# Low weight parts split in halves at the seams, retention queries and memory queries in merged products, and a last row block finished in quarters, in a 1-core float32 layer stack

## Chip, core and metric

One core of a Trainium2 chip runs the whole program once. The metric is device time in microseconds (us), the median over runs. One further execution was taken by the hardware profiler, and every row below is of that execution.

## What is computed

The input x is 256 tokens by 1024 features in float32. In order:

```python
x = x + postnorm(retention(rmsnorm(x)))            # 4 heads, q and k 256 wide, v and gate 512 wide
x = x + postnorm(ffn_0(rmsnorm(x)))                # d_ff 2816, gated
k, v = shared_kv(rmsnorm(x))
x = x + postnorm(dilated_attention(x, k, v))
x = x + postnorm(ffn_1(rmsnorm(x)))
for l in range(2):                                 # hybrid mixer
    x = x + mixer_l(rmsnorm(x))                    # gated linear attention, conv, latent attention
    x = x + memory_attention_l(rmsnorm(x), mem)    # 4 heads, keys and values from 256 memory rows
out = rmsnorm(x) * gain
```

Each postnorm is weighed by a gain row of its own; in the retention, queries and keys pass a rotation (cosine and sine of the position) after their product.

## The kernel before

**Products in three parts.** Weights and activations are each held as a high part and a low part. A product is three matmuls into the same PSUM tile (high by high, high by low, low by high; the helper `product`, L650 to L652). `ahl` and `bhl` hold the normed activations in that form, turned, with the high part beside the low part.

**The weight stream.** All weights come in one stream of chunks of up to 128x2048 float32 (1 MB). SP (SyncE) loads them into `raw` (3 buffers). ScalarE (ACT) copies out the high part (`whi`, L1491) and VectorE (DVE) takes the difference as the low part (`wlo`, L2069); both have 3 buffers. TensorE (PE) waits on `lo_ready` before a chunk and gives `chunk_used` at its end. The order on each engine is written out by hand: every block calls `used`, `passed`, `catch_up` or `split_lo`, which set after how much other work the split of a chunk stands on the engine.

**Forms of a product on PE.** `features` puts weights as the stationary operand and runs three matmuls of 256 columns each per 128x128 weight tile (L650 to L652, `pair<-ahl,whi`). `tokens` has the activations stationary and weights moving, 512 columns. `up_tile` (L735) is the merged form: `wlo` by the high activations in 256 columns (L762, in other places L749), then `whi` by high and low activations side by side in 512 columns (L768, L752); the two halves of its result have to be summed afterwards by a reader. The retention's queries and keys and the memory queries use three-matmul forms; the feed-forward blocks use the merged one.

**Seams.** Where a block ends in a postnorm and the next begins, DVE runs `add_post`: it weighs the product by the gain (`weigh`, L2137, four of 128x512), adds the first 128 tokens to x (L2149), and the second 128 tokens in quarters of 256 columns (L2159). The norm factors come from POOL (GpSimd, L514). PE turns x into feature-major form by transposes (`turn_rows`, L886); ACT writes the high rows of the turned x (L1545), DVE the low rows (L2097), eight of each. There are four such seams: retention to ffn 0 (A), ffn 0 to dilated attention (B), dilated attention to ffn 1 (C), ffn 1 to mixer 0 (D). At each a low split of a whole chunk (L2069) stands on DVE in front of `add_post`. In A and C (`in_pairs`) the second 128 tokens are weighed after the first addition, in B and D before it. In mixer 0, `tokens` waits for two low rows at a time through `turned_lo`. `spread_rows` (L930) spreads the new norm factors over the partitions by PE and stands at the third of the places between matmuls of the first block of the mixer.

**Memory attention (twice).** The memory queries are one block of 512 columns in two chunks. PE goes over both chunks for the first half of the heads (signal `q_half`, ACT copies it at L1998), then over both again for the second half, with the scores of heads 0 and 1 (L1391) in the middle; ACT copies the second half (L2022). The softmax chain of a head is: largest score (DVE, L2757, L2758), exponential (ACT, L2006), reciprocal and scaling (DVE, L2772, L2776), turning by PE, copy (ACT, L2011), mixing with the values by PE (L1412).

**The end.** The last output product is added to x by DVE in `add_product`: the first 128 tokens whole (L2167), then each half of the second 128 tokens (L2170, L2175). `final_gain` stands between these two: it waits for the final gain row (`gain_in`) and multiplies one half by it (L2181). The gain row is loaded by POOL (L556) once the last head of the memory attention is mixed, since its buffer `gain_row` holds the memory values until then:

```python
pool.wait_ge(mixed, mix_base(DEPTH - 1) + MEM_H)
load_gain(4)
```

ACT squares and sums x (L2047, L2049, L2051), POOL makes the norm factors (L514), DVE (L2803, L2806, L2808) and ACT (L2054) scale, and SP (L498) and ACT (L2056) store.

## Time and profile before

| | us |
|---|---|
| runs | 1208.84, 1209.09, 1210.03 |
| median of the runs | 1209.09 |
| the profiled execution's own time | 1209.77 |
| its span, first to last instruction | 1208.0 |
| PE matmuls busy | 1196.6 (99% of the span) |
| PE weight loads busy | 1061.2 (88%) |
| DVE busy | 862.9 (71%) |
| ACT busy | 704.8 (58%) |
| POOL busy | 146.6 (12%) |
| mean DMA rate | 177 GB/s |

Busy time of PE is modelled at its ends, so it can't be read as idle-free work; what an instruction costs is read from the distance between two starts. The mean granted clock of TensorE is 0.999 of full speed (2.4 GHz). In a row of the timeline the first number is the start in us from the span's start, the second how long it took (or how long the group took, where "x8" or the like stands at the end), and what stands in brackets is the engine's idle time ahead of it and what ended it.

### The profile page before, as it was taken

Reading aid. Unit: us, or ns where it says so; the run is one execution under the profiler, and the core shown is the slowest. Engines: PE = TensorE matmul, PEld = TensorE weight load, DVE = VectorE, ACT = ScalarE, POOL = GpSimd, SP = SyncE. Lnnn points to the kernel's source line nnn. Section 1 sums busy time; section 2 is a strip of 40 time slices with the busy share of each in tenths; the row PEclk is TensorE's granted clock in tenths of the full one; section 3 lists DMA queues with packets and bytes.
Section 4 is the critical chain, followed back from the end, with each engine's and each line's share of the span. In section 5 each row is a group of like instructions: output and inputs, shape, how many; then the busy total and the mean of one; then the engine's idle time right before and its main releaser. Section 6 shows DMA issues by size and latency. Waiting matters only on the chain.

```text
span 1208.0 us, 19263 instructions
## 1 busy us (share of the span) xinstructions
PE 1196.6 (99%) x7614; PEld 1061.2 (88%) x7614; DVE 862.9 (71%) x1262; ACT 704.8 (58%) x1044; POOL 146.6 (12%) x185
## 2 busy tenths in 40 slices
PE   9999999999999999999999999999999999999997
PEld 8888888888888989999988888888899898999896
DVE  5566666876677898888887877677766567566665
ACT  6443345755566755555556765556676557566554
POOL 1000001200000100000000310430201511001500
PEclk9999999999999999999999999999999999999999
DMA  9644434755554644444444765654454453453331
GB/s 369 247 166 176 174 139 160 249 206 195 188 196 143 238 156 163 162 163 165 163 164 157 273 209 175 207 178 156 137 195 140 141 209 112 145 185 140 135 140 53
DMA packets 32711, 213.48 MB, mean 177 GB/s; under 512 B 3745, under 2 KB 4018, under 8 KB 11634
## 3 DMA queue, kind: packets, MB, share of 16 engines
q1 hardware_dynamic: 30546, 202.12, 48.0%
q0 software_dynamic: 1936, 9.90, 2.1%
q8 instruction: 60, 0.98, 0.3%
q10 hardware_dynamic: 144, 0.26, 0.1%
q14 instruction: 25, 0.20, 0.0%
HBM read 211.23 MB, written 1.05 MB: 176 GB/s over the span
## 4 chain that ended last, share of the span: by engine, by line
PE 97%; DVE 1%; ACT 1%; issue 1%; DMA 0%; POOL 0%; SPq 0%; ACTq 0%; DVEq 0%; POOLq 0%
PE pair L768 18%; PE pair L650 16%; PE pair L652 15%; PE pair L651 15%; PE pair L762 10%; PE bank L650 3%; PE bank L652 3%; PE bank L651 3%; PE bank L1059 1%; PE bank L886 1%; PE pair L752 1%; PE bank L1068 1%; PE bank L1081 1%; PE bank L1412 1%; PE bank L1391 1%
## 5 line engine op out<-in xcount | busy, mean ns | idle before, releaser
L2069 DVE TENSOR_TENSOR wlo<-raw,whi 128x2048 fp32r<-128x2048 f32 (+3 forms) x197 | 427.5, 2176 | 146.4 <-ACT whi L1491 145.6
L1491 ACT ACTIVATE whi<-raw 128x2048 fp32r<-128x2048 f32 (+3 forms) x197 | 358.2, 1821 | 169.5 <-PE pair L652 141.7
L768 PE MATMUL pair<-ahl,whi 128*128 128x512 f32 x832 | 208.8, 391 | 0.0
L768 PEld LDWEIGHTS pair<-ahl,whi 128*128 128x128 f32 x832 | 153.1, 188 | 29.5
L650 PE MATMUL pair<-whi,bhl 128*128 128x512 f32 (+3 forms) x416 | 150.7, 362 | 0.1
L652 PE MATMUL pair<-whi,bhl 128*128 128x512 f32 (+3 forms) x416 | 146.0, 351 | 0.0
L651 PE MATMUL pair<-wlo,bhl 128*128 128x512 f32 (+3 forms) x416 | 145.8, 351 | 0.0
L762 PE MATMUL pair<-ahl,wlo 128*128 128x256 f32 x832 | 115.2, 282 | 0.0
L762 PEld LDWEIGHTS pair<-ahl,wlo 128*128 128x128 f32 x832 | 110.6, 191 | 3.8
L650 PE MATMUL pair<-whi,ahl 128*128 128x512 f32 (+3 forms) x288 | 109.1, 379 | 0.9 <-DVE ahl L2097 0.9
L650 PE MATMUL pair<-ahl,whi 128*128 128x256 f32 x364 | 105.8, 291 | 0.5 <-issue 0.5
L652 PE MATMUL pair<-whi,ahl 128*128 128x512 f32 (+3 forms) x288 | 106.1, 368 | 0.0
L651 PE MATMUL pair<-wlo,ahl 128*128 128x512 f32 (+3 forms) x288 | 106.0, 368 | 0.0
L651 PE MATMUL pair<-ahl,whi 128*128 128x256 f32 x364 | 103.0, 283 | 0.0
L652 PE MATMUL pair<-ahl,wlo 128*128 128x256 f32 x364 | 103.0, 283 | 0.0
L650 PEld LDWEIGHTS pair<-whi,bhl 128*128 128x128 f32 x416 | 78.4, 188 | 9.6 <-issue 1.5
L652 PEld LDWEIGHTS pair<-whi,bhl 128*128 128x128 f32 x416 | 78.3, 188 | 7.6
L651 PEld LDWEIGHTS pair<-wlo,bhl 128*128 128x128 f32 x416 | 78.4, 189 | 7.4 <-issue 0.2
L650 PEld LDWEIGHTS pair<-ahl,whi 128*128 128x128 f32 x364 | 69.9, 192 | 1.9 <-issue 1.3
L651 PEld LDWEIGHTS pair<-ahl,whi 128*128 128x128 f32 x364 | 69.9, 192 | 0.2
L652 PEld LDWEIGHTS pair<-ahl,wlo 128*128 128x128 f32 x364 | 69.8, 192 | 0.0
L650 PE MATMUL bank<-whi,bhl 128*128 128x512 f32 x176 | 68.8, 391 | 0.0
(340 smaller groups left out, 1959.9 us busy)
## 6 DMA issues: line engine op xcount, KB each, us to landing
raw<-wstream_d SPq DMA_DIRECT2D x159, 1024.0 KB, 4.8
raw<-wstream_d SPq DMA_DIRECT2D x26, 768.0 KB, 4.3
arena<-mem_cols_d POOLq DMA_DIRECT2D x5, 1024.0 KB, 6.6
raw<-wstream_d SPq DMA_DIRECT2D x4, 832.0 KB, 5.8
raw<-wstream_d SPq DMA_DIRECT2D x4, 800.0 KB, 4.6
raw<-wstream_d SPq DMA_DIRECT2D x6, 512.0 KB, 3.8
gain_row<-rows_d POOLq DMA_DIRECT2D x5, 512.0 KB, 3.9
raw<-wstream_d SPq DMA_DIRECT2D x2, 576.0 KB, 3.4
```

Of the source, the lines that this page charges most:

```text
L650: pe.matmul(out_ap, lhi, rhi, start=first, stop=False, skip_group_check=True)
L651: pe.matmul(out_ap, lhi, rlo, start=False, stop=False, skip_group_check=True)
L652: return pe.matmul(out_ap, llo, rhi, start=False, stop=last, skip_group_check=True)
L752: mm = pe.matmul(pair[:, p, f, :], whi[:, slot, sl], both, start=False, stop=k == KD - 1, skip_group_check=True)
L762: pe.matmul(pair[:, p, f, SEQ:2 * SEQ], wlo[:, slot, sl], acts[f][:, k, 0, :], start=k == 0, stop=False, skip_group_check=True)
L768: mm = pe.matmul(pair[:, p, f, :], whi[:, slot, sl], both, start=False, stop=k == KD - 1, skip_group_check=True)
L886: mm = pe.transpose(bank[:, k // 2, (k % 2 * NT + t) * P:(k % 2 * NT + t + 1) * P], x[:, t, k * P:(k + 1) * P], ident[:, :])
L1059: mm = pe.matmul(to, keys_queries[rows, 3 + i // 2, own], keys_queries[rows, i // 2, keys], start=True, stop=True)
L1068: mm = pe.transpose(bank[:, 2 * h + qt, s:s + P], d_p[h][:, qt * DIL_W + s:qt * DIL_W + s + P], ident[:, :])
L1081: pe.matmul(out_t[h].rearrange("p (q c) -> p q c", q=NT), v[:, kt, h * ATT_HD:(h + 1) * ATT_HD], pt[h][:, :, 2 * kt * P:(2 * kt + 1) * P], ...
L1491: act.activation(whi[:, n % RING, 0:width[n]], raw[:, n % RAW, 0:width[n]], ACT.Copy).then_inc(hi_ready, 1)
L2069: dve.tensor_tensor(wlo[:, n % RING, 0:width[n]], raw[:, n % RAW, 0:width[n]], whi[:, n % RING, 0:width[n]].bitcast(F32), ALU.subtract).th ...
```

## The change

The change has five parts.

1. **Retention, heads 1 to 3.** The block of 512 query and key columns becomes two blocks of 256, each one chunk in the merged form (`up_tile`). ACT copies out the half of the result that came with the low activations (`ret_cross`), DVE sums (`rotate_part`) and rotates queries and keys apart. `r_cross` and `r_u` lie in `xn`, which is free there.
2. **Memory queries.** The block of 512 columns becomes two blocks of 256 in the merged form, with `q_cross` on ACT and `q_sum` on DVE. The first waits for high and low rows of the turned x each by its own signal. The scores of heads 0 and 1 stand in the middle of the second. Each block is now done with a chunk of its own, so the split of the next chunk can follow earlier: ACT splits the high part of one chunk before the first exponentials and of the next before `mem_pt(0)`, DVE splits the low part of the first before the first `mem_max`.
3. **Seams.** The low split of the chunk that stood in front of `add_post` is cut in two (`split_half`): the first 1024 columns before `add_post`, the other 1024 after it, with a semaphore `half_low` for the first. PE waits for `half_low` before the chunk and for `lo_ready` at its middle. In the seams B and D `weigh(1, 1)` moves behind the first addition.
4. **Mixer 0.** `tokens(rows_apart=True)` goes over high and low activation rows separately, and waits for each row alone. `spread_rows` goes to the fourth place, the end of the second chunk, and PE's wait for `spread_out` goes behind the next block.
5. **The end.** `add_last` replaces `add_product` with `final_gain`: x is added and multiplied by the gain in quarters of 128x512, and the wait for the gain row stands in front of the first addition. The factor of the second 128 tokens comes by `last_var`. ACT scales the first 128 tokens whole and one half of the second, DVE the last half by one `tensor_scalar`.

The chunk plan, and PE:

```diff
+        blocks += [("block", "ret_w_in", 0, cols, r(KD)) for cols in ((queries, keys) if h else (np.concatenate([queries, keys]),))]
...
-        blocks.append(("block", "mem_wq_2", l, mem, r(KD)))
+        for h in range(0, MEM_H, 2):
+            blocks.append(("block", "mem_wq_2", l, mem[h * MEM_HD:(h + 2) * MEM_HD], r(KD)))
...
+                    if rows_apart and k == 0:
+                        pe.wait_ge(half_low, w.up("half_low"))
+                    elif c >= len(FIRST_PARTS):
...
+                    if rows_apart and k == 0:
+                        order = [("high", 0)] + [i for s in range(1, len(ks)) for i in (("high", s), ("low", s - 1))] + [("low", len(ks) - 1)]
+                        for which, s in order:
+                            sl = slice(s * wd, (s + 1) * wd)
+                            (high_row if which == "high" else low_row)(s)
+                            if (which, s) == ("high", len(ks) // 2):
+                                pe.wait_ge(lo_ready, c + 1)
+                            for t in range(NT):
+                                if which == "high":
+                                    mm = pe.matmul(pair[:, p, t, 0:wd], tile(hi[:, k0 + s, :], t), whi[:, slot, sl], start=s == 0, stop=False, skip_group_check=True)
+                                    mm = pe.matmul(pair[:, p, t, 0:wd], tile(hi[:, k0 + s, :], t), wlo[:, slot, sl], start=False, stop=False, skip_group_check=True)
+                                else:
+                                    mm = pe.matmul(pair[:, p, t, 0:wd], tile(lo[:, k0 + s, :], t), whi[:, slot, sl], start=False, stop=False, skip_group_check=True)
...
+                if held is not None:
+                    pe.wait_ge(half_low, w.up("half_low"))
+                else:
+                    pe.wait_ge(lo_ready, c + 1)
...
+                if held is not None or rows is not None:
+                    high_there, low_there = rows or (high_row, low_row)
...
+                        (high_there if step == "low" else low_there)(k)
+                        if held is not None and (step, k) == ("low", KD // 2):
+                            pe.wait_ge(lo_ready, c + 1)
...
-                features("v", ahi, alo, lhs_ready=None if h else cols_ready)
                 if h:
+                    up_tile()
+                    up_tile()
...
-                    tokens("v", ahi, alo, lhs_ready=ready, between=[nothing, nothing, spread_rows])
+                    ready = turn_rows(added, (sums_weighed, more, rest), rows_apart=True)
+                    tokens("v", ahi, alo, lhs_ready=ready, between=[nothing, nothing, nothing, spread_rows], rows_apart=True)
...
-                pe.wait_ge(spread_out, w.at("spread"))
                 cn_done = drained("v")
                 tokens("a", ahi, alo)
                 gqk_done = drained("a")
 
+                pe.wait_ge(spread_out, w.at("spread"))
...
+                up_tile(rows=(rows_there(turned_hi), rows_there(turned_lo)))
+                first_q = drained("v")
+
+                def first_scores():
+
+                    pe.wait_ge(*first_q)
+                    pe.wait_ge(keys_ready, l + 1)
+                    mem_scores(0)
+                    mem_scores(1)
+
+                up_tile(between=[first_scores])
```

ACT and DVE:

```diff
+            def ret_cross():
+
+                p, n, _ = w.next_block("v")
+                if summed_crosses:
+                    act.wait_ge(*summed_crosses[-1])
+                act.activation(r_cross, pair[:, p, :, SEQ:2 * SEQ], ACT.Copy).then_inc(cross_out, 1)
+                summed_crosses.append((drained_v[p], n))
...
+                def q_cross(half):
+
+                    p, _, _ = w.next_block("v")
+                    act.activation(e_cross[half], pair[:, p, :, SEQ:2 * SEQ], ACT.Copy).then_inc(cross_out, 1)
...
+                passed()
+                q_cross(0)
+                catch_up()
...
                 passed()
-                passed()
-                act.activation(e_q[:, 1, :], pair[:, p, 1, :], ACT.Copy).then_inc(drained_a[p], 1)
-                split_hi(w.chunk - 2)
+                q_cross(1)
+                catch_up()
...
+            def split_half(last):
+
+                n = split[0]
+                part = slice(CW // 2 * last, CW // 2 * (last + 1))
+                assert width[n] == CW
+                dve.wait_ge(hi_ready, n + 1)
+                dve.tensor_tensor(wlo[:, n % RING, part], raw[:, n % RAW, part],
+                                  whi[:, n % RING, part].bitcast(F32), ALU.subtract).then_inc(lo_ready if last else half_low, 1)
+                split[0] += last
...
                 if not in_pairs:
                     weigh(1, 0)
-                    weigh(1, 1)
                 dve.wait_ge(post_ready, half_done[0])
...
                 if in_pairs:
                     weigh(1, 0)
-                    weigh(1, 1)
+                weigh(1, 1)
...
-            def final_gain():
-
+            def add_last():
+
+                quarters = [(t, slice(i * D // 2, (i + 1) * D // 2)) for t in range(NT) for i in range(2)]
                 dve.wait_ge(gain_in, 16 * w.up("gain"))
-                dve.wait_ge(x_half, 4 * 3 + 2 * DEPTH)
-                dve.tensor_tensor(xn[:, 1, 0:D // 2], x[:, 1, 0:D // 2], gain_row[:, 0:D // 2], ALU.mult).then_inc(gained, 1)
+                w.chunk += 1
+                for i, (t, part) in enumerate(quarters):
+                    if i % 2 == 0:
+                        p, n, _ = w.next_block("v")
+                    if i < 3:
+                        dve.wait_ge(half_summed, w.up("half"))
+                    else:
+                        dve.wait_ge(chunk_used, w.chunk)
+                    ins = dve.tensor_tensor(x[:, t, part], x[:, t, part], pair[:, p, i % 2, :], ALU.add)
+                    ins.then_inc(drained_v[p] if i % 2 else x_half, 1)
+                    if i % 2:
+                        dve.wait_ge(drained_v[p], n)
+                    else:
+                        dve.wait_ge(x_half, 4 * 3 + 2 * DEPTH + t)
+                    dve.tensor_tensor(xn[:, t, part], x[:, t, part], gain_row[:, part], ALU.mult).then_inc(gained, 1)
 
             def mem_low(n, g):
...
+            def rotate_part(h, b):
+
+                p, n, _ = w.next_block("v")
+                dve.wait_ge(cross_out, w.up("cross"))
+                dve.tensor_tensor(r_u, pair[:, p, :, 0:SEQ], r_cross, ALU.add).then_inc(drained_v[p], 1)
...
+                catch_up()
+                split_half(0)
+                passed()
                 add_post()
+                split_half(1)
...
+                def q_sum(half):
+
+                    p, _, _ = w.next_block("v")
+                    dve.wait_ge(cross_out, w.up("cross"))
+                    dve.tensor_tensor(e_qT[:, 2 * half:2 * half + 2, :], pair[:, p, :, 0:SEQ], e_cross[half], ALU.add).then_inc(drained_v[p], 1)
...
+                passed()
+                q_sum(0)
+                catch_up()
...
                 passed()
-                passed()
+                q_sum(1)
                 mem_max(2)
                 mem_head(0)
-                split_lo(w.chunk - 2)
+                catch_up()
                 mem_weigh(2, 3)
...
             dve.wait_ge(x_ssq, NT * (4 + 2 * DEPTH) + 3)
-            dve.tensor_scalar(var_eps[:, 0:1], sq_sum[:, 0:1], sq_sum[:, 1:2], EPS, ALU.add, ALU.add).then_inc(rstd_step, 1)
-            dve.scalar_tensor_tensor(xn[:, 0, second], x[:, 0, second], x_rstd[:, 0:1], gain_row[:, second], ALU.mult, ALU.mult).then_inc(x_ready, 1)
+            dve.tensor_scalar(var_eps[:, 1:2], sq_sum[:, 0:1], sq_sum[:, 1:2], EPS, ALU.add, ALU.add).then_inc(last_var, 1)
+            dve.wait_ge(gained, 4)
             dve.wait_ge(x_rstd_ready, NT * (4 + 2 * DEPTH) + 2)
-            dve.scalar_tensor_tensor(xn[:, 1, second], x[:, 1, second], x_rstd[:, 1:2], gain_row[:, second], ALU.mult, ALU.mult).then_inc(x_ready, 1)
+            dve.tensor_scalar(xn[:, 1, D // 2:D], xn[:, 1, D // 2:D], x_rstd[:, 1:2], None, ALU.mult).then_inc(x_ready, 1)
```

What moves on the engines is shown at three places. The first is DVE at the seam D, ffn 1 to mixer 0. The names are: `wlo<-raw,whi` the low split, `xn<-bank,gain_row` the weighing, `x<-xn,stat,x` the additions, `ahl<-bank,cols,ahl` a low row. Before:

```order
L2069 TENSOR_TENSOR wlo<-raw,whi 128x2048 [waits hi_ready]
L2137 SCALAR_TENSOR_TENSOR xn<-bank,gain_row 128x512 [waits ssq_ready,gain_in,chunk_used]
L2137 SCALAR_TENSOR_TENSOR xn<-bank,gain_row 128x512 [waits ssq_ready] x3
L2149 SCALAR_TENSOR_TENSOR x<-xn,stat,x 128x1024 [waits rstd_ready,post_ready]
L2159 SCALAR_TENSOR_TENSOR x<-xn,stat,x 128x256 [waits rstd_ready,post_ready]
L2159 SCALAR_TENSOR_TENSOR x<-xn,stat,x 128x256
L2159 SCALAR_TENSOR_TENSOR x<-xn,stat,x 128x256 [waits post_ready]
L2159 SCALAR_TENSOR_TENSOR x<-xn,stat,x 128x256
L2097 SCALAR_TENSOR_TENSOR ahl<-bank,cols,ahl 128x256 [waits turned_hi]
```

Now:

```order
L2125 TENSOR_TENSOR wlo<-raw,whi 128x1024 [waits hi_ready]
L2193 SCALAR_TENSOR_TENSOR xn<-bank,gain_row 128x512 [waits ssq_ready,gain_in,chunk_used]
L2193 SCALAR_TENSOR_TENSOR xn<-bank,gain_row 128x512 [waits ssq_ready] x2
L2204 SCALAR_TENSOR_TENSOR x<-xn,stat,x 128x1024 [waits rstd_ready,post_ready]
L2193 SCALAR_TENSOR_TENSOR xn<-bank,gain_row 128x512 [waits ssq_ready]
L2214 SCALAR_TENSOR_TENSOR x<-xn,stat,x 128x256 [waits rstd_ready,post_ready]
L2214 SCALAR_TENSOR_TENSOR x<-xn,stat,x 128x256
L2214 SCALAR_TENSOR_TENSOR x<-xn,stat,x 128x256 [waits post_ready]
L2214 SCALAR_TENSOR_TENSOR x<-xn,stat,x 128x256
L2125 TENSOR_TENSOR wlo<-raw,whi 128x1024 [waits hi_ready]
L2153 SCALAR_TENSOR_TENSOR ahl<-bank,cols,ahl 128x256 [waits turned_hi]
```

The whole split of 2048 columns ahead of the weighing has become one of 1024 ahead and one of 1024 between the last addition and the first low row. The fourth weighing is behind the first addition.

The second place is DVE in the memory attention of layer 0, from the statistics of the norm on (`stat<-bank 128x2` is the largest score of a head). Before:

```order
L2765 TENSOR_SCALAR stat<-stat 128x2 [waits x_rstd_ready]
L2767 TENSOR_SCALAR stat<-stat 128x2
L2757 TENSOR_REDUCE stat<-bank 128x2 [waits exp_done,scored,dve_step]
L2758 TENSOR_TENSOR stat<-stat 128x2 [waits dve_step]
L2772 RECIPROCAL stat<-stat 128x2 [waits exp_done]
```

Now:

```order
L2866 TENSOR_SCALAR stat<-stat 128x2 [waits x_rstd_ready]
L2868 TENSOR_SCALAR stat<-stat 128x2
L2852 TENSOR_TENSOR arena<-pair,arena 128x512 [waits cross_out,chunk_used,dve_step]
L2115 TENSOR_TENSOR wlo<-raw,whi 128x2048 [waits hi_ready]
L2858 TENSOR_REDUCE stat<-bank 128x2 [waits exp_done,scored]
```

The sum of the two parts of the first queries and a split of a whole chunk have come in front of the first head's largest score.

The third place is DVE at the end of the program, where `x<-x,pair` adds the last product and `xn<-x,gain_row` multiplies by the gain. Before:

```order
L2167 TENSOR_TENSOR x<-x,pair 128x1024 [waits half_summed,chunk_used]
L2170 TENSOR_TENSOR x<-x,pair 128x512 [waits half_summed]
L2181 TENSOR_TENSOR xn<-x,gain_row 128x512 [waits x_half,gain_in]
L2175 TENSOR_TENSOR x<-x,pair 128x512 [waits chunk_used]
L2803 SCALAR_TENSOR_TENSOR xn<-x,stat,gain_row 128x512 [waits x_rstd_ready]
L2805 TENSOR_SCALAR stat<-stat 128x1 [waits x_ssq]
L2806 SCALAR_TENSOR_TENSOR xn<-x,stat,gain_row 128x512
L2808 SCALAR_TENSOR_TENSOR xn<-x,stat,gain_row 128x512 [waits x_rstd_ready]
```

Now:

```order
L2242 TENSOR_TENSOR x<-x,pair 128x512 [waits half_summed,gain_in,chunk_used]
L2248 TENSOR_TENSOR xn<-x,gain_row 128x512 [waits x_half]
L2242 TENSOR_TENSOR x<-x,pair 128x512 [waits half_summed]
L2248 TENSOR_TENSOR xn<-x,gain_row 128x512 [waits drained_by_dve1]
L2242 TENSOR_TENSOR x<-x,pair 128x512 [waits half_summed]
L2248 TENSOR_TENSOR xn<-x,gain_row 128x512 [waits x_half]
L2242 TENSOR_TENSOR x<-x,pair 128x512 [waits chunk_used]
L2248 TENSOR_TENSOR xn<-x,gain_row 128x512 [waits drained_by_dve0]
L2909 TENSOR_SCALAR stat<-stat 128x1 [waits x_ssq]
L2912 TENSOR_SCALAR xn<-xn,stat 128x512 [waits x_rstd_ready,gained]
```

Three additions and one product with the gain have become four additions and four products with it, and the wait `gain_in` has come from the first product with the gain to the first addition.

## Rows read from the trace of the kernel before

**Rows 1.** The page: the chain that ended last, by engine.

```profile
PE 97%; DVE 1%; ACT 1%; issue 1%; DMA 0%; POOL 0%; SPq 0%; ACTq 0%; DVEq 0%; POOLq 0%
```

**Rows 2.** Timeline of PE, first 24 matmuls of the memory queries, three-matmul form.

```profile
984.03 0.28 PE L650 MATMUL pair<-ahl,whi 128*128 128x256 f32 x1
...
986.79 0.28 PE L652 MATMUL pair<-ahl,wlo 128*128 128x256 f32 x1
```

**Rows 3.** Timeline of PE, one chunk in merged form (ffn 0).

```profile
360.10 2.08 PE L762 MATMUL pair<-ahl,wlo 128*128 128x256 f32 x16
362.01 3.82 PE L768 MATMUL pair<-ahl,whi 128*128 128x512 f32 x16
365.67 0.39 PE L650 MATMUL bank<-whi,bhl 128*128 128x512 f32 x1
```

**Rows 4.** Timeline of DVE at seam A.

```profile
201.56 2.29 DVE L2069 TENSOR_TENSOR wlo<-raw,whi 128x2048 fp32r<-128x2048 f32 x1 [5.16 <-ACT whi L1491]
...
205.15 1.28 DVE L2149 SCALAR_TENSOR_TENSOR x<-xn,stat,x 128x1024 f32<-128x1024 f32 x1
...
207.55 1.66 DVE L2159 SCALAR_TENSOR_TENSOR x<-xn,stat,x 128x256 f32<-128x256 f32 x4
209.85 0.48 DVE L2097 SCALAR_TENSOR_TENSOR ahl<-bank,cols,ahl 128x256 fp32r<-128x256 f32 x1 [0.64 <-ACT ahl L1545]
...
213.00 2.28 DVE L2069 TENSOR_TENSOR wlo<-raw,whi 128x2048 fp32r<-128x2048 f32 x1
```

**Rows 5.** Timeline of POOL at seam A: the two norm factors.

```profile
204.12 0.58 POOL L514 TENSOR_TENSOR stat<-stat 128x1 f32<-128x1 f32 x1
...
206.68 0.56 POOL L514 TENSOR_TENSOR stat<-stat 128x1 f32<-128x1 f32 x1
```

**Rows 6.** Timeline of PE at seam A: the second up tile.

```profile
215.68 0.52 PE L762 MATMUL pair<-ahl,wlo 128*128 128x256 f32 x3
```

**Rows 7.** Timeline of DVE at seam D.

```profile
847.52 2.63 DVE L2137 SCALAR_TENSOR_TENSOR xn<-bank,gain_row 128x512 f32<-128x512 f32 x4
850.07 1.27 DVE L2149 SCALAR_TENSOR_TENSOR x<-xn,stat,x 128x1024 f32<-128x1024 f32 x1
...
853.69 3.23 DVE L2097 SCALAR_TENSOR_TENSOR ahl<-bank,cols,ahl 128x256 fp32r<-128x256 f32 x8 [0.76 <-ACT ahl L1545]
```

**Rows 8.** Timeline of PE at seam D: last matmul, turning, first chunk of mixer 0.

```profile
850.94 0.28 PE L652 MATMUL pair<-bhl,wlo 128*128 128x256 f32 x1
851.50 1.94 PE L886 MATMUL bank<-ident,x 128*128 128x128 f32 x16 [0.28 <-DVE x L2149]
...
854.71 0.47 PE L650 MATMUL pair<-whi,ahl 128*128 128x512 f32 x1 [0.93 <-DVE ahl L2097]
```

**Rows 9.** Timeline of DVE, ACT and PE in the first memory attention.

```profile
994.02 0.69 DVE L2757 TENSOR_REDUCE stat<-bank 128x2 f32<-128x512 f32 x1 [4.61 <-issue]
...
998.87 1.91 ACT L1491 ACTIVATE whi<-raw 128x2048 fp32r<-128x2048 f32 x1
1000.68 0.59 ACT L2011 ACTIVATE arena<-bank 128x512 f32<-128x512 f32 x1
...
1001.68 0.59 PE L1412 MATMUL bank<-arena,gain_row 128*128 128x256 f32 x2
```

**Rows 10.** Timeline of DVE and POOL at the end.

```profile
1196.17 0.65 POOL L556 DMA_DIRECT2D gain_row<-rows_d  x1 [35.64 <-PE bank L1412]
...
1198.49 1.22 DVE L2167 TENSOR_TENSOR x<-x,pair 128x1024 f32<-128x1024 f32 x1 [2.00 <-PE pair L652]
1199.78 0.69 DVE L2170 TENSOR_TENSOR x<-x,pair 128x512 f32<-128x512 f32 x1
1200.57 0.69 DVE L2181 TENSOR_TENSOR xn<-x,gain_row 128x512 f32<-128x512 f32 x1
1201.18 0.68 DVE L2175 TENSOR_TENSOR x<-x,pair 128x512 f32<-128x512 f32 x1
```

**Rows 11.** DMA issues from 1190 us on: KB each, us from issue to landing.

```profile
gain_row<-rows_d POOLq DMA_DIRECT2D x1, 512.0 KB, 3.8
```

155 lines of the change are left out of this document (79 added, 76 removed).

## Prediction, made before the changed kernel was run

> **What bounds the kernel now.** The page is read first: the chain that ended last is 97% PE, 1% DVE, 1% ACT and 1% issue [rows 1]. PE's product stream is the clock of the program, so an edit is worth what it takes off PE's stream or off a stretch in which PE stands still. The timelines come next, to find these stretches. PE stands only at the seams and at the end. At seam D it starts turning 0.56 us after its last matmul's start, against 0.12 us for a next start in that stream, because the first addition is late, and then waits 0.93 us for a low row [rows 2, 8]. At the end nothing is left on PE, and DVE, POOL and the stores make a serial chain from 1198.49 us on [rows 10].
>
> **Part 1, retention.** Three-matmul form: 23 distances from 984.03 to 986.79 us, 0.12 us each, so a chunk of 48 takes 5.76 us [rows 2]. The queries of the memory attention are shown; the retention's have the same form. Merged form: 16 matmuls from 360.10 to 362.01 us and 16 of double width to 365.67 us, in all 5.57 us [rows 3]. A chunk saves 0.19 us; heads 1 to 3 have two each, 6 x 0.19 = 1.14 us gained. The added ACT copies and DVE sums (six each, near 0.7 us by the 128x512 rows of [rows 10]) lie beside PE; DVE has 5.16 us idle ahead of its split in this period [rows 4]. If that cover were gone, the next block that uses the same PSUM pair would wait: ACT copy and DVE sum (0.6 and 0.7 us) behind one split each (1.9 and 2.3) [rows 4, 9, 10] make about 5.5 us, against the 5.57 us of the merged chunk in between. So the cover just holds in the worst order, and I take the whole 1.14.
>
> The trace has 0.12 us for 256 columns and 3.66/16 = 0.229 us for 512 [rows 2, 3], so one double-width matmul is 0.011 us cheaper than two. The Trainium skill, page "TensorE: Matmul & The Clock Gate", section "Back-to-back issue gap", has the isolated gap at N/2.4 + 2.5 ns, where a double-width matmul saves only 2.5 ns; by it the 96 pairs of the retention would give 0.24 us, and the total would be 0.9 us longer. The rows decide.
>
> **Part 3, seams.** A half split is half of 2.29 us [rows 4] plus a little, at most the 1.28 of another 1024-column instruction there: I take 1.2.
> Seam A: the first addition starts at 205.15; the factor it needs is there at 204.12 + 0.58 = 204.70 [rows 4, 5]. The half split puts DVE 1.1 us ahead, so the addition starts at about 204.8, and PE's work up to the turning moves up by about 0.4. The last four additions need the second factor, ready at 206.68 + 0.56 = 207.24; they begin at about 207.35 instead of 207.55 and end at 209.0 [rows 4, 5]. Then comes the second half, until 210.2, so the first low row moves from 209.85 to 210.2, the eight rows of 0.39 end at 213.35, and the next split at 215.6. It ended at 213.00 + 2.28 = 215.28, and PE took its second up tile at 215.68 [rows 4, 6]. That up tile could start at 215.3 now and waits for the split: of 0.4 us about 0.15 is kept. Seam C has the same pattern (additions, rows and split within 0.1 us of A's spacings): 0.12.
> Seam B has D's order of additions. What it can gain is the lateness of the turning, 0.44 us as at D (below), from 0 up to all of it; I take 0.3, nearer to the upper end, since no up tile stands behind its rows as at A.
> Seam D: four weighings end at 847.52 + 2.63 = 850.15, then the addition at 850.07, so DVE alone bounds it [rows 7]. With 1.1 us less ahead and one weighing behind, x is there before PE's last matmul ends. The turning starts at 850.94 + 0.12 = 851.06 instead of 851.50, 0.44 earlier [rows 8]. By rows, PE waits for one high row, not for two low ones, and starts the first chunk behind the turning (1.94) and a few products, at about 853.2 instead of 854.71. Its 24 double-width matmuls take 24 x 0.229 = 5.5 us [rows 3], to 858.7. The second chunk needs its low part: rows of 3.23 us start, after the second half, at about 853.6 instead of 853.69, and the split of 2.28 [rows 4] ends between 859.0 and 859.1. So the second chunk starts at about 859.0, against 854.71 + 5.5 = 860.2 before: 1.2 us gained. Bounds: from 0.5 (the low rows at the old adds' end plus 1.2, which is 854.15) to 1.5 (PE alone).
> Moving `spread_rows` and its wait costs nothing: the next block of `tokens` covers it; without cover it would be two 128-column matmuls, under 0.2 us.
> The second half keeps a `raw` buffer some 6 us longer. The next load into it lands before the next chunks are through PE (5.57 us each, three ahead), so nothing.
> Seams: 0.15 + 0.3 + 0.12 + 1.2 = 1.8 us gained.
>
> **Part 2, memory attention.** Four chunks at 0.19 give 0.76 us on PE. But the split of a whole chunk now stands on DVE ahead of the first head's largest score. The first up tile ends at about 984.03 + 5.57 = 989.6 [rows 2, 3]; ACT's copy and high split (1.9) bring it to 992.4 [rows 9], the low split (2.3) to 994.7. The largest score was at 994.02 after 4.61 us idle, and now comes 0.57 later [rows 9]. The softmax chain carries this on: the copy L2011 goes from 1000.68 to 1001.25, ends 0.59 later at 1001.84, and mixing (L1412) starts at 1001.92 instead of 1001.68 [rows 9]. So the merged form's gain is not kept and PE is 0.24 us later: two layers, 0.48 us lost. Bounds: -0.76 (all kept) to +1.1 (the whole 0.57 twice).
>
> **Part 5, the end, decides.** The gain row is issued by POOL at 1196.17 and takes 3.8 us to landing: 1199.97 [rows 10, 11]. Before, the wait for it stood behind two additions (1198.49, 1199.78) and cost nothing, as the product with the gain ran at 1200.57. Now it stands ahead of the first addition, with all of DVE's end queued behind it, and ACT's squares, POOL's factors and the stores behind DVE. The first addition starts at 1200.0. A quarter is an addition and a product: addition to product 0.79 us (1199.78 to 1200.57), product to addition 0.61 (to 1201.18), together 1.40 [rows 10]. The fourth addition starts at 1200.0 + 3 x 1.40 = 1204.2, before it was 1201.18: 3.0 us later. What follows (last square, sum, POOL, scaling, store) is as long as before, since ACT's scaling of the first rows fits in POOL's time. SP's first store waits for that scaling, which is done about a us before the last half is, so the last half's store still ends last. So 3.0 us lost; bounds 2.5 (0.61 for each of the six steps would end it at 1203.66) and 3.6 (0.79 for each).
> The Trainium skill, page "DMA: Bandwidth & Descriptors", section "Anatomy of one DMA", has a DMA at about 2.0 us + bytes/436e9, here 3.2 us against the 3.8 of [rows 11]; by it the row lands 0.6 earlier and the end loses 2.4.
>
> **The sum.** -1.14 - 1.8 + 0.48 + 3.0 = +0.54 us on the profiled execution's 1209.77, that is 1210.3. That execution is 0.7 above the median of the runs, 1209.09, so the prediction for the median is **1209.6 us**.
>
> **Rivals.**
> *The gain row costs nothing at the end*: it would have to be in before 1198.5. Then the quarters hide beside the last products and the end gains about 0.3: -1.14 - 1.8 + 0.48 - 0.3 = -2.8, 1206.3 us. Against it: POOL can't issue before the last mixing, and 3.8 us is measured. The Trainium skill, page "DMA: Bandwidth & Descriptors", section "Rules for kernel authors", says to wait on a DMA's semaphore late; this change does the opposite.
> *Memory attention keeps its gain*: if the low split comes before the scores (high split right at the end of the first up tile), -0.76 instead of +0.48: 1208.4 us. For it: DVE is idle 4.61 us there [rows 9]; against it: the chunk is free only when the up tile ends.
> *DVE becomes the bound at the seams* (the slower end): the additions wait for POOL's factors, not for DVE, so the half split ahead gives nothing and the half behind costs its 1.2 us less the 0.64 and 0.76 us that DVE idled ahead of the low rows [rows 4, 7]. The rows are then 0.5 later at each seam, and the split, with 0.4 us to spare at A (215.28 to 215.68) [rows 4, 6], makes PE wait. It decides where rows move by more than 0.4. The seams then give 0 instead of 1.8, and with the end at its upper bound the sum is -1.14 + 0.48 + 3.6 = +2.9: 1212.0 us.
> *The merged forms save nothing* (a loss of 0.9 in the retention, by a cheaper gap than the rows show): 1210.5 us.
>
> **Chances.** My forecast 0.5, the memory rival 0.15, merged forms 0.07, DVE at the seams 0.12, no cost at the end 0.1, the rest unknown. Range 1207.2 to 1212.0, from the memory and seam cases with the bounds of the end. What the runs of this kernel can tell from no change is 0.2%, 2.4 us, so below 1206.7 is faster and above 1211.5 slower: faster 0.13, same 0.74, slower 0.13.
>
> **What would show it.** In the new profile, DVE's first addition of the last product starts at 1200 less what was gained before it, with an idle time that ends with the gain row; four additions 1.40 apart; the stores 3 us later against PE's last matmul. Merged chunks of 5.57 us in the retention. At seam D a first chunk that starts 0.1 us after the turning ends. `mem_max` behind a low split. The prediction is wrong if DVE doesn't idle for the gain row, or if PE waits in the retention for a sum.

## The result, and the profile after

The changed kernel takes 1211.26 us (median of 20 runs, 1210.38 to 1211.85), the kernel before 1209.68 us (20 runs on the same chips, 1208.63 to 1210.03). The ratio is 1.0014, interval 1.0008 to 1.0020: the change makes the program slower by 1.6 us, and that is within the 0.2% that the prediction called no change. The forecast was 1209.6 with a range of 1207.2 to 1212.0. The forecast change was +0.54 us, the measured one +1.6 us in the medians and +1.2 us in the profiled spans. One of the 11 executions of run 2 below (1472.63 us) and one of run 3 (2403.10 us) were slow ones, and no ratio uses them.

| | before | changed |
|---|---|---|
| median of the runs | 1209.68 | 1211.26 |
| span of the profiled execution | 1208.0 | 1209.2 |
| PE matmuls busy | 1196.6 | 1194.2 |
| DVE busy | 862.9 | 871.6 |
| ACT busy | 704.8 | 709.3 |
| share of PE in the chain that ended last | 97% | 91% |

PE has 2.4 us less to do, and the program is longer. The page of the changed kernel, the chain by engine, answers to [rows 1]:

```profile
PE 91%; DVE 3%; ACT 2%; issue 1%; DMA 1%; POOL 0%; SPq 0%; DVEq 0%; POOLq 0%; ACTq 0%
```

DVE has gone from 1% to 3%, ACT from 1% to 2%, and DMA from 0% to 1%. The waits of PE say where else to look (us in total, times, longest; the two waits of the first 12 us are left out):

```profile
PE bank L654 <- DVE bhl L2430: 0.8, 1, 0.8
PE bank L1448 <- ACT arena L2056: 0.4, 2, 0.2
PE pair L654 <- DVE wlo L2115: 0.2, 1, 0.2
```

The waits of the prediction at seam D (0.93 us for a low row, [rows 8]) are gone, but there is one in ffn 0 (L654 waits for `bhl`, the low part of the product that goes into the output matrix) that nobody forecast.

The ledger of the whole program comes from one question asked at many places: how much earlier does the same PE instruction start than before? Both starts are from the two timelines of PE. The two executions are level where the changed part begins: the first query chunk of head 1 starts at 42.05 us before and at 42.06 us now.

| PE instruction | before | changed | PE ahead by | what lies between |
|---|---|---|---|---|
| scores of retention head 0 | 53.57 | 53.20 | 0.37 | one head in merged form |
| scores of head 2 | 129.75 | 128.60 | 1.15 | two more heads |
| seam A, first turning | 206.49 | 204.70 | 1.79 | first half split |
| seam A, second up tile | 215.79 | 214.24 | 1.55 | second half split |
| ffn 0, fifth output product | 235.66 | 234.97 | 0.69 | stall |
| seam B, turning | 396.28 | 395.15 | 1.13 | first half |
| behind it | 399.52 | 398.68 | 0.84 | second half |
| seam C, first turning | 661.23 | 659.72 | 1.51 | first half |
| spreading of factors in ffn 1 | 675.07 | 673.78 | 1.29 | second half |
| seam D, turning | 851.50 | 849.76 | 1.74 | first half |
| turning of the latent block | 874.94 | 872.66 | 2.28 | rows apart |
| memory 0, turning of head 1 | 1002.54 | 1000.43 | 2.11 | merged queries, low split |
| memory 1, turning of head 1 | 1182.32 | 1180.38 | 1.94 | the same |
| last matmul | 1200.71 | 1198.78 | 1.93 | |
| end of the span | 1208.0 | 1209.2 | -1.2 | the end |

So the retention gains 1.15, the seams 0.4, 0.15, 0.45 and 1.0 (2.0 in all), the memory attention loses 0.17 twice, ffn 0 loses 0.87 (unrounded starts), and the end loses 3.1. The sum is -1.15 - 2.0 + 0.35 + 0.87 + 3.1 = +1.2 us.

A merged chunk of the retention, in PE's timeline of the changed kernel, is as long as in [rows 3], 53.20 - 47.63 = 5.57 us:

```profile
47.63 2.08 PE L794 MATMUL pair<-ahl,wlo 128*128 128x256 f32 x16
49.54 3.83 PE L800 MATMUL pair<-ahl,whi 128*128 128x512 f32 x16
53.20 1.03 PE L997 MATMUL bank<-arena 128*128 128x256 f32 x4
```

Seam D, timeline of DVE, answers to [rows 7]:

```profile
848.61 0.69 DVE L2193 SCALAR_TENSOR_TENSOR xn<-bank,gain_row 128x512 f32<-128x512 f32 x1
849.68 1.67 DVE L2214 SCALAR_TENSOR_TENSOR x<-xn,stat,x 128x256 f32<-128x256 f32 x4 [0.39 <-POOL stat L517]
851.28 1.22 DVE L2125 TENSOR_TENSOR wlo<-raw,whi 128x1024 fp32r<-128x1024 f32 x1
852.41 3.22 DVE L2153 SCALAR_TENSOR_TENSOR ahl<-bank,cols,ahl 128x256 fp32r<-128x256 f32 x8
855.55 2.28 DVE L2115 TENSOR_TENSOR wlo<-raw,whi 128x2048 fp32r<-128x2048 f32 x1
```

and PE's, to [rows 8]:

```profile
849.64 0.28 PE L656 MATMUL pair<-bhl,wlo 128*128 128x256 f32 x1
849.76 2.09 PE L918 MATMUL bank<-ident,x 128*128 128x128 f32 x16
...
852.05 0.39 PE L694 MATMUL pair<-whi,ahl 128*128 128x512 f32 x1
...
857.88 0.50 PE L654 MATMUL pair<-whi,ahl 128*128 128x512 f32 x1 [0.23 <-DVE wlo L2115]
```

The turning follows the last matmul after 0.12 us where it was 0.56, the first chunk starts at 852.05, and the second waits for its low part until the split has ended at 857.83: this is the course the prediction wrote down, to 0.2 us once PE's 1.3 us of lead is added back (851.05, 853.34 and 859.17 us against 851.06, 853.2 and 859.0).

The end, timeline of DVE and POOL's load, answers to [rows 10]:

```profile
1194.24 0.65 POOL L559 DMA_DIRECT2D gain_row<-rows_d  x1 [35.82 <-PE bank L1448]
...
1198.24 0.69 DVE L2242 TENSOR_TENSOR x<-x,pair 128x512 f32<-128x512 f32 x1 [3.69 <-DMA gain_row<-rows_d]
1198.96 0.69 DVE L2248 TENSOR_TENSOR xn<-x,gain_row 128x512 f32<-128x512 f32 x1
1199.57 0.68 DVE L2242 TENSOR_TENSOR x<-x,pair 128x512 f32<-128x512 f32 x1
...
1202.24 0.68 DVE L2242 TENSOR_TENSOR x<-x,pair 128x512 f32<-128x512 f32 x1
```

DVE idles 3.69 us and the trace names the gain row as what it waited for; from POOL's issue to the first addition it is 4.00 us. The fourth addition starts at 1202.24; with PE's lead of 1.93 the old place would be 1201.18 - 1.93 = 1199.25, so it is 2.99 us late.

### The profile page after: what moved, and what is told of

Its sections match the earlier page's. It is cut to its first block, busy times and chain, and to the rows that moved or that the text cites. A ratio compares the mean times of both kernels' runs of the same rounds, so it can differ in the third digit from the quotient of the medians.

```text
span 1209.2 us, 18982 instructions
## 1 busy us (share of the span) xinstructions
PE 1194.2 (99%) x7454; PEld 1052.0 (87%) x7454; DVE 871.6 (72%) x1284; ACT 709.3 (59%) x1051; POOL 147.3 (12%) x185
## 4 chain that ended last, share of the span: by engine, by line
PE 91%; DVE 3%; ACT 2%; issue 1%; DMA 1%; POOL 0%; SPq 0%; DVEq 0%; POOLq 0%; ACTq 0%
PE pair L800 19%; PE pair L654 14%; PE pair L656 13%; PE pair L655 13%; PE pair L794 10%; PE bank L654 3%; PE bank L656 3%; PE bank L655 3%; PE pair L784 1%; ACT whi L1517 1%; DMA raw<-wstream_d 1%; PE bank L1094 1%; PE bank L1103 1%; PE bank L1116 1%; DVE wlo L2115 1%
## 5 line engine op out<-in xcount | busy, mean ns | idle before, releaser
L2115 DVE TENSOR_TENSOR wlo<-raw,whi 128x2048 fp32r<-128x2048 f32 (+2 forms) x193 | 418.6, 2174 | 130.0 <-ACT whi L1517 129.1
L800 PE MATMUL pair<-ahl,whi 128*128 128x512 f32 x960 | 240.1, 392 | 0.0
L800 PEld LDWEIGHTS pair<-ahl,whi 128*128 128x128 f32 x960 | 176.7, 188 | 33.9
L654 PE MATMUL pair<-whi,bhl 128*128 128x512 f32 (+3 forms) x416 | 150.9, 363 | 0.1
L794 PE MATMUL pair<-ahl,wlo 128*128 128x256 f32 x960 | 132.1, 283 | 0.0
L794 PEld LDWEIGHTS pair<-ahl,wlo 128*128 128x128 f32 x960 | 126.7, 191 | 4.6 <-issue 0.6
L654 PE MATMUL pair<-whi,ahl 128*128 128x512 f32 (+3 forms) x280 | 106.1, 379 | 0.2 <-DVE wlo L2115 0.2
L654 PEld LDWEIGHTS pair<-whi,bhl 128*128 128x128 f32 x416 | 78.4, 188 | 9.7 <-issue 1.5
L654 PE MATMUL bank<-whi,bhl 128*128 128x512 f32 x176 | 68.9, 392 | 0.8 <-DVE bhl L2430 0.8
L655 PE MATMUL bank<-wlo,bhl 128*128 128x512 f32 x176 | 68.6, 390 | 0.0
L656 PE MATMUL bank<-whi,bhl 128*128 128x512 f32 x176 | 68.6, 390 | 0.0
L556 POOL TENSOR_TENSOR arena<-arena,rstd_row 128x256 f32<-128x256 f32 x40 | 29.6, 739 | 265.3 <-DVE arena L2443 265.3
L654 PE MATMUL pair<-ahl,whi 128*128 128x256 f32 x204 | 59.8, 293 | 0.0
L654 PEld LDWEIGHTS pair<-whi,ahl 128*128 128x128 f32 x280 | 52.6, 188 | 7.8 <-issue 0.7
```

Of the source, the lines that this page charges most:

```text
L556: pool.tensor_tensor(f_gate[i % 2], f_u[i % 2][:, 0, :], rstd_row[:, :], ALU.mult).then_inc(gate_scaled, 1)
L654: pe.matmul(out_ap, lhi, rhi, start=first, stop=False, skip_group_check=True)
L655: pe.matmul(out_ap, lhi, rlo, start=False, stop=False, skip_group_check=True)
L656: return pe.matmul(out_ap, llo, rhi, start=False, stop=last, skip_group_check=True)
L794: pe.matmul(pair[:, p, f, SEQ:2 * SEQ], wlo[:, slot, sl], acts[f][:, k, 0, :], start=k == 0, stop=False, skip_group_check=True)
L800: mm = pe.matmul(pair[:, p, f, :], whi[:, slot, sl], both, start=False, stop=k == KD - 1, skip_group_check=True)
```

## Experiments

Every kernel below was also profiled. Executions differ in their first 31 us by up to 1.6 us (the last section). So times at one place are compared after taking off the difference that PE had at 42 us, where head 1 begins; where this is done it is said.

### The end: the wait, or the four products?

Run 1 moves only the wait:

```diff
-                dve.wait_ge(gain_in, 16 * w.up("gain"))
                 w.chunk += 1
...
+                    if i == 0:
+                        dve.wait_ge(gain_in, 16 * w.up("gain"))
                     dve.tensor_tensor(xn[:, t, part], x[:, t, part], gain_row[:, part], ALU.mult).then_inc(gained, 1)
```

> The changed kernel, with the wait for the gain row moved from ahead of the first addition of the end to ahead of the first product with the gain. Theory (the wait is what delays the end, and each quarter costs DVE one addition and one product of 1.33 us): the first addition starts when PE has it, at about 1196.6 us instead of 1198.24, the product follows the landing at about 1198.2, so the fourth addition is one step of 0.72 us earlier, at about 1201.5, and the span falls from 1209.2 to about 1208.5 us. Rival (DVE waits for PE or POOL and the gain row only seems to be last): nothing moves, the span stays at 1209.2 within 0.2.

Measured: span 1208.9, median 1210.96 us, ratio to before 1.0009 (1.0000 to 1.0019). Timeline of DVE:

```profile
1196.36 0.69 DVE L2241 TENSOR_TENSOR x<-x,pair 128x512 f32<-128x512 f32 x1 [1.31 <-PE pair L656]
1198.73 0.69 DVE L2249 TENSOR_TENSOR xn<-x,gain_row 128x512 f32<-128x512 f32 x1 [1.69 <-DMA gain_row<-rows_d]
...
1202.01 0.67 DVE L2241 TENSOR_TENSOR x<-x,pair 128x512 f32<-128x512 f32 x1
```

PE is 0.48 us later here than in the changed kernel (its last matmul starts at 1199.26 against 1198.78: 0.14 us of it was there at 42 us, and 0.27 comes from a longer stall in ffn 0, below). Without that the fourth addition would be at 1201.53, 0.71 us earlier, as expected. The wait still stands ahead of three of the four additions, so most of the loss stays.

Run 2 puts the whole end of the kernel before back (`add_product(final_gain)`, the three scalings on DVE, the old stores).

> The changed kernel with the end of the kernel before (whole addition, half, product with the gain, half, the three scalings). Theory: the loss of the end is 3.1 us and the rest of the change has gained 1.9, so the fourth addition (second half of the second tokens) starts at 1199.25 and the span is 1206.1 us, about 1208.0 on the median, 0.15% under the kernel before. Rival (the trace of one execution misleads and the rest of the change gains nothing): the span is that of the kernel before, 1208.0, or more.

Measured: span 1206.1, median 1208.06 us, ratio 0.9987 (0.9977 to 0.9996). The span is the expected one, though two small deviations cancel in it: PE was 0.21 us ahead at 42 us, and the stall in ffn 0 was 0.20 us longer. The end alone turns a change that gains into one that loses.

Run 3 keeps the quarters and takes the wait away by loading the gain row early, into a place of its own that is free by then:

```diff
+        last_gain = cut(2048, D)
...
-            pool.wait_ge(mixed, mix_base(DEPTH - 1) + MEM_H)
-            load_gain(4)
+            pool.dma_start(last_gain, rows_in[4].partition_broadcast(P)).then_inc(gain_in, 16)
```

> The changed kernel, with the last gain row loaded early into a buffer of its own, so that the end is in quarters but never waits for the load. Theory (the landing sets the end, not the four pairs on DVE): additions and products run behind PE, the fourth addition starts when PE's last matmul is done, near 1199.3, and the span is 1206.0 to 1206.3 us. Rival (four products with the gain on DVE are themselves the bound): the fourth addition comes 1.0 us or more after PE's last matmul, and the span is 1207 us or more.

Measured: span 1207.5, median 1209.25 us, ratio 0.9998 (0.9988 to 1.0007). Here the rival is right. Timeline of PE (its last matmul), then of DVE:

```profile
1199.44 0.39 PE L656 MATMUL pair<-whi,bhl 128*128 128x512 f32 x1
```

```profile
1196.56 0.69 DVE L2242 TENSOR_TENSOR x<-x,pair 128x512 f32<-128x512 f32 x1 [1.34 <-PE pair L656]
1197.28 0.69 DVE L2248 TENSOR_TENSOR xn<-x,arena 128x512 f32<-128x512 f32 x1
...
1200.56 0.68 DVE L2242 TENSOR_TENSOR x<-x,pair 128x512 f32<-128x512 f32 x1
```

Nothing waits, all eight instructions stand back to back at 0.72 and 0.61 us, and the fourth addition comes 1.12 us after PE's last matmul; in run 2 it comes 0.46 us after it (1199.33 against 1198.87). From the start of PE's last matmul to the end of the span it takes 7.28 us in the kernel before, 7.26 in run 2, 8.04 in run 3, 9.67 in run 1 and 10.39 in the changed kernel. Of the 3.1 us of the end, 2.35 are the wait (10.39 - 8.04), and 0.8 the quarters themselves. Three products with the gain now stand ahead of the last addition where one stood before, and that addition comes 0.65 us later behind PE (1.12 - 0.47); the other 0.1 us is behind it (1206.13 - 1199.33 = 6.80 us to the end in run 2, 1207.48 - 1200.56 = 6.92 in run 3).

### Memory attention: the split in front of the largest score

Run 4 cuts the low split in halves, around the score:

```diff
                 q_sum(0)
-                catch_up()
+                halves = split_two()
+                halves(0)
                 mem_max(0)
+                halves(1)
                 mem_weigh(0, 1)
```

> The changed kernel, with the whole low split that stands ahead of the first head's largest score in both memory attentions cut in two halves of 1024 columns, one ahead of that score and one behind it. Theory (this split is what delays the softmax chain and uses up the gain of the merged queries): the largest score starts at about 991.3 us instead of 992.17, the exponentials 0.9 earlier, the first mixing 0.3 to 0.45 earlier than 999.47 as PE has its stream to run first, and the span falls by 0.6 to 0.9 us. Rival (PE's own stream, or ACT's split in front of the copy, sets the first mixing): the mixing moves by less than 0.1 and the span by less than 0.2 us.

Measured, one execution: span 1208.5 (1209.2 in the changed kernel), although PE was 0.77 us later in it when it came to the memory attention (0.21 us from the start, 0.54 from a longer stall in ffn 0). The largest score of the changed kernel, and of run 4, in DVE's timelines:

```profile
989.96 2.29 DVE L2115 TENSOR_TENSOR wlo<-raw,whi 128x2048 fp32r<-128x2048 f32 x1 [1.01 <-ACT whi L1517]
992.17 0.68 DVE L2858 TENSOR_REDUCE stat<-bank 128x2 f32<-128x512 f32 x1
```

```profile
990.73 1.23 DVE L2138 TENSOR_TENSOR wlo<-raw,whi 128x1024 fp32r<-128x1024 f32 x1 [1.01 <-ACT whi L1517]
992.05 0.69 DVE L2878 TENSOR_REDUCE stat<-bank 128x2 f32<-128x512 f32 x1
992.86 1.22 DVE L2138 TENSOR_TENSOR wlo<-raw,whi 128x1024 fp32r<-128x1024 f32 x1
```

Less 0.77, the score starts at 991.28 (expected 991.3). The first mixing starts at 999.56 in run 4 and at 999.47 in the changed kernel, 0.68 earlier once the 0.77 is taken off, and behind it PE has made up 0.77 us; the second layer gives 0.77 more. The theory holds, and the gain is twice what was expected: 1.5 us for both layers. Where it came from stands in PE's timeline of the changed kernel:

```profile
998.15 1.13 PE L1427 MATMUL bank<-tables,arena 128*128 128x256 f32 x4
999.47 1.13 PE L1448 MATMUL bank<-arena,gain_row 128*128 128x256 f32 x4 [0.19 <-ACT arena L2056]
```

The wait for ACT's copy (L1448, 0.19) is the small visible part. Single starts show the rest: the first score starts 0.34 us after the instruction ahead of it and the second 0.32 after the first, the first mixing 0.57 after the last score and the second mixing 0.32 after the first. In run 4 these four distances are 0.12, 0.22, 0.22 and 0.22, in all 0.77 us less.

### ffn 0: a stall that the seam leaves behind

PE's fifth output product in ffn 0 waits for a row that is late. In the changed kernel, PE, then ACT at the seam:

```profile
233.76 0.39 PE L656 MATMUL bank<-whi,bhl 128*128 128x512 f32 x1
234.97 0.50 PE L654 MATMUL bank<-whi,bhl 128*128 128x512 f32 x1 [0.82 <-DVE bhl L2430]
```

```profile
216.55 1.92 ACT L1517 ACTIVATE whi<-raw 128x2048 fp32r<-128x2048 f32 x1 [1.70 <-DMA raw<-wstream_d]
```

Before, ACT started this split at 216.47 without a wait, with PE 1.55 us behind where it is now:

```profile
216.47 1.98 ACT L1491 ACTIVATE whi<-raw 128x2048 fp32r<-128x2048 f32 x1
```
The chain of waits of the changed kernel runs through the load, start and length:

```profile
208.75 7.78 DMA raw<-wstream_d
```

The second half split gave the `raw` buffer back at 208.56, and the load was issued at 208.75, 4.7 us later than before (204.03). And it took 7.8 us, where it took 4.9 before. DMA issues between 208 and 217 us in the changed kernel (KB each, median us to landing):

```profile
raw<-wstream_d SPq DMA_DIRECT2D x3, 1024.0 KB, 7.7
arena<-mem_cols_d POOLq DMA_DIRECT2D x1, 1024.0 KB, 9.1
gain_row<-rows_d POOLq DMA_DIRECT2D x1, 512.0 KB, 4.7
```

POOL issues a gain row (207.99) and 1 MB of memory columns (208.63) within a microsecond of the load. Run 5 moves the second of them behind the norm factors:

```diff
             load_gain(1)
-            pool.dma_start(mem_t[1], mem_cols_in).then_inc(mem_in_sem, 16)
             raw_rsqrt(D * EPS)
+            pool.dma_start(mem_t[1], mem_cols_in).then_inc(mem_in_sem, 16)
```

> The changed kernel, with POOL's load of the memory columns (1 MB) at the seam from retention to ffn 0 issued after the norm factors instead of right behind the gain row. Theory (the third weight load after the seam starts late, since the second half split holds the raw buffer, and is then slowed by POOL's loads, so that ACT's high split, DVE's rows and PE's first output product of ffn 0 come late): the load that took 7.8 us takes about 5.5, ACT waits under 0.6 us for it instead of 1.7, PE's stall near 234 us (1.2 to 1.75 us from start to start in five executions so far, where 0.33 is the rest's) is gone, and the span falls by 0.9 us or more, to about 1208.3. Rival (the late release alone is enough): ACT still waits 1.5 us and the stall stays.

Measured: span 1208.2, median 1210.20 us, ratio 1.0006 (0.9996 to 1.0016). ACT and PE in its timelines:

```profile
215.15 1.93 ACT L1517 ACTIVATE whi<-raw 128x2048 fp32r<-128x2048 f32 x1 [0.51 <-DMA raw<-wstream_d]
```

```profile
233.56 0.39 PE L656 MATMUL bank<-whi,bhl 128*128 128x512 f32 x1
233.90 0.50 PE L654 MATMUL bank<-whi,bhl 128*128 128x512 f32 x1
```

The load that ACT waits for takes 6.6 us instead of 7.8, ACT waits 0.51 us instead of 1.70, and the distance of the two PE starts is 0.34 instead of 1.21. PE was 0.20 us ahead of the changed kernel at 42 us and is 1.08 ahead at 234 us: 0.88 us came back, the whole stall.

Run 6 keeps POOL's loads and puts the second half of the split ahead of the weighing at seam A only:

```diff
             split_half(0)
+            split_half(1)
             passed()
             add_post(in_pairs=True)
-            split_half(1)
```

> The changed kernel, with both halves of the low split ahead of the weighing at the seam from retention to ffn 0 alone; the other three seams keep one half behind. Theory (the half behind costs more in ffn 0 than it gains at the seam): the first turning comes at about 205.4 us instead of 204.70 (0.64 to 0.7 given back), the third load is issued 4 us earlier, and the stall near 234 us is gone: PE's output product there starts at about 234.6 instead of 234.97 in the changed kernel, 0.4 us earlier, and 0.4 to 1.1 earlier than in the other executions. Rival (the stall has another cause): the product starts at 235.6 or later and the span grows.

Measured: span 1208.3, median 1210.51 us, ratio 1.0007 (0.9998 to 1.0017). PE was 0.49 us ahead of the changed kernel at 42 us. Relative to that, the first turning is 0.69 late, the second up tile 0.42, and the output product (234.04 us) 0.44 early, with 0.34 between the two starts. Both expectations hold: the half behind gains 0.4 us at the seam and costs 0.9 in ffn 0. The stall was there in each of the other executions with that half behind and POOL's load in its place: 1.21 us between the starts in the changed kernel, 1.48, 1.41, 1.75 and 1.75 in runs 1 to 4, 1.55 in run 7. So it is larger on the average than in the one execution of the changed kernel, which may be a part of the difference between 1.2 us in span and 1.6 in the medians; single executions can't show it. In the kernel before, and in runs 5, 6, 8, 9 and 10, the distance is 0.33 or 0.34.

### Seam D: rows or halves?

Run 7 takes the order by rows away in mixer 0 (`rows_apart` off on PE, the rows' single signals off on ACT and DVE) and leaves the halves and the moved spreading.

> The changed kernel, with the first block of mixer 0 again in the old order, waiting for two low rows at a time; the halves stay. Theory (order by rows is what gains at the seam from ffn 1 to mixer 0): PE starts the first chunk when two low rows are there, at about 853.4 us instead of 852.05, the second chunk at about 858.9 instead of 857.88, 1.0 us later, and the span grows by that. Rival (the half split ahead carries the gain): the second chunk starts within 0.2 us of 857.88.

Measured, one execution: span 1210.8 us. PE:

```profile
853.94 0.47 PE L654 MATMUL pair<-whi,ahl 128*128 128x512 f32 x1 [1.22 <-DVE ahl L2153]
```

Less the 0.5 us that PE was late before the seam, the first chunk starts at 853.4 and the second at 858.97 (859.49), 1.1 us later than in the changed kernel. PE's lead over the kernel before is 0.82 us ahead of this seam (674.25 against 675.07) and 0.82 behind it (874.12 against 874.94), so the halves alone gain nothing here: earlier additions only make PE wait 1.22 us for the same rows. The order by rows turns the lead into time. What it would gain without the halves was not run.

### The retention alone

Run 8 is the kernel before with the merged retention and nothing else.

> The kernel before, with the merged form of the retention's queries and keys alone. Theory (0.19 us a chunk by the distances of PE's starts, six chunks, nothing waits for the two sums): PE is 0.37, 0.76 and 1.15 us ahead after the heads 1, 2 and 3, stays 1.15 ahead to the end, and the span is 1206.85 us. Rival (a double-width matmul saves 2.5 ns only): 0.24 us ahead.

Measured, one execution: span 1206.2, 1208.39 us. PE was 0.96 us ahead of the kernel before at 42 us already. From there the lead grows by 0.38, 0.38 and 0.39 us over the three heads, to 2.11, as expected for each. But at seam A it falls to 1.78 and stays there: DVE's first addition stands 0.46 us idle behind the weighing. What ended that idle time is not clear from the trace (the factor's instruction on POOL had ended 0.8 us earlier), and it is left open. So the retention's own gain is shown; that all of it reaches the end in the kernel before is not.

### Put together

Run 9 has the changed kernel's retention, merged memory queries, seams and rows, with the end of run 2, the halves of run 4 and the later load of run 5.

> The changed kernel with three edits together: the end of the kernel before, the halves of the low split around the first head's largest score in both memory attentions, and the memory columns of the first seam loaded after the norm factors. Theory (the three causes are separate places on PE's path and add up): 1209.2 - 3.1 (end) - 1.5 (memory attention) - 0.9 (ffn 0) = 1203.7 us of span, about 1205.6 on the median, 0.3% under the kernel before. Rival (what one place gains is lost at the next wait, as at the seams): a span of 1205 us or more, not clearly under that with the old end alone, 1206.1.

Measured: span 1203.8, median 1205.46 us, ratio to before 0.9966 (0.9954 to 0.9978). Behind the first 12 us, the view of PE's waits names one alone in it:

```profile
PE pair L653 <- DVE wlo L2112: 0.2, 1, 0.2
```

Run 10 is the same with seam A as in run 6 and POOL's load where it was.

> As the run before, but at the first seam both halves stand ahead of the weighing and the memory columns are loaded where they were. Theory: the half behind is worth its place only where no load is in its way; the seam gives back 0.7 us at the turning and 0.47 at the second up tile, the stall is gone here too, so the span is 0.3 to 0.5 us above that of the run before. Rival (the late load costs more than the seam gains even without POOL's load in its way): this one is the faster.

Measured: span 1204.2, median 1205.18 us, ratio 0.9966 (0.9954 to 0.9978). In the trace PE is 0.36 us later than in run 9 behind the seam, as expected; the medians can't tell the two apart. Both are faster than the kernel before by 0.34%, each with 6 executions, and the causes add up: 1209.2 - 3.1 - 1.5 - 0.9 = 1203.7 us of span against 1203.8 measured.

## Why the prediction was right, and where not

**Retention: right.** 1.15 us against 1.14. The distance of PE's starts gave the price, and the cover that "just holds in the worst order" held: PE waits for no sum in the retention. The figure of the isolated gap, 0.24 us for three heads, is refuted by the rows: the lead after one head, 0.37 us, is already more.

**The end: right in mechanism, and in size by small errors that cancel.** Forecast 3.0, measured 3.1. The load was the named releaser. It took 3.9 us, and the first addition started 4.00 us after the issue, against 3.8 in the forecast. The step was 1.33 us, not 1.40: 0.72 from addition to product and 0.61 back, so three steps took 4.0 us and not 4.2. The 0.79 of [rows 10] held 0.07 us more, and the trace doesn't name what for. What follows the last addition is 0.1 us longer than before, where the forecast had it as long. That the old end would have come out 0.3 us faster in quarters, as the first rival had it, was wrong: run 3 has the row in time and is 0.8 us slower than the old end, since each quarter brings a product with it. Run 1 gained 0.7 us by moving one wait by one instruction. The Trainium skill, page "DMA: Bandwidth & Descriptors", section "Rules for kernel authors", says to wait on a DMA's semaphore late; run 1 agrees with it in direction.

**Seams: the sum right, by errors that cancel.** Forecast 1.8, measured 2.0. D was 1.0 against 1.2: its second chunk started at 857.88 us where it started at 860.27 before, and of this 2.39 PE had 1.29 already, so 1.1 were gained; another 0.1 went when PE started again behind its wait (0.34 us to the next start, where 0.23 is the pace). A gained 0.4 and C 0.45 where 0.15 and 0.12 were forecast. There the term was mis-sized at the first low row: it was put at 210.2 on the old clock, but it came at 208.47, which with PE's lead of 1.15 is 209.6. The last additions started at 205.76, not at 207.35 - 1.15 = 206.2. POOL's second factor had been taken at its old time, but POOL was itself held up by DVE (last section) and is no longer. B kept 0.15 of the 0.3. Runs 6 and 7 take A and D apart; B and C rest on the ledger alone. The prediction also had `spread_rows` as two matmuls; the trace has four, 0.11 us apart.

**The `raw` buffer: the step that failed.** The prediction wrote: "The second half keeps a `raw` buffer some 6 us longer. The next load into it lands before the next chunks are through PE (5.57 us each, three ahead), so nothing." It cost 0.87 us in the profiled execution and up to 1.4 in others. Two things were missed. The reader that matters is not PE but ACT, which splits the chunk long before PE needs it and has the gate's copies and DVE's splits queued behind. And no price was put on the load, which now starts within a microsecond of 1.5 MB of POOL's loads. At the 4.8 us that is the median of the kernel's loads of 1 MB it would have landed at 208.75 + 4.8 = 213.6 us, ahead of the 214.84 at which ACT had finished the work in front of the split, and cost nothing (an estimate from these rows). Runs 5 and 6 each take one of the two away, the load beside it or the late start, and each ends the stall. At seam C, where POOL issues its 1 MB some 13 us behind the gain row (676.17 us), ACT waits 0.36 us and PE not at all.

**Memory attention: mechanism right, size nearly.** Forecast a loss of 0.24 us per layer, measured 0.17. The largest score was forecast 0.57 us late; the forecast's own terms give 994.7 - 994.02 = 0.68, and with PE's lead of 2.28 put back the trace has 992.17 + 2.28 - 994.02 = 0.43. The bound of -0.76 for both layers was too narrow: with the halves of run 4 the two layers are 2 x (0.17 - 0.77) = -1.2 us against the kernel before. The merged form is 0.38 of the 0.60 per layer. The other 0.2 lay in the old queries, of which the prediction read only the first 24 matmuls: at the next two, PE's starts stand 0.26 and 0.22 us apart where 0.12 is the pace (987.05 and 987.27 us in layer 0, 1166.83 and 1167.05 in layer 1), 0.24 us that the new block doesn't have.

**Total.** Forecast +0.54 on the trace, measured +1.2: the difference is the 0.87 of ffn 0, less 0.2 at the seams; the smaller deviations of the memory attention and of the end cancel. The median missed by more, 1211.26 against 1209.6: 0.6 us of these 1.7 is the kernel before, whose median was 1209.09 in three runs and 1209.68 in twenty. That the result still lies in the range is luck in part. The range's upper end was made for a loss at the seams and a longer end, and nothing in it was meant for the stall in ffn 0.

## What to carry to other kernels

Cut an instruction in two only after asking what the second half holds: here it held a load buffer, and the price was paid 25 us later on another engine, not at the seam. A wait placed at the head of a loop delays all that doesn't need it; put it at its first user. When a load can be early, check that what remains is not simply too much work between the last matmul and the store. Where a change gives lead, look in the trace at the next reader of each resource in order of time, since a lead that meets a wait there is gone.
